# Scores of the next two heads moved right behind this couple's products with values, in the first model's attention

**Profiler page.** How to read it: one execution, slowest core, us unless ns; L and a number is a source line. 1 busy time by engine, 2 the same in 40 slices (tenths; PEclk the granted TensorE clock), 3 DMA queues, 4 the chain that set the end, 5 groups by cost and what they waited for, 6 DMA issues and landing times. The chain is left out here.

```text
span 3584.6 us, 53211 instructions
## 1 busy us (share of the span) xinstructions
PE 3518.6 (98%) x21547; PEld 2874.6 (80%) x21547; DVE 2136.5 (60%) x3001; ACT 1397.5 (39%) x1599; POOL 0.2 (0%) x4
## 2 busy tenths in 40 slices
PE   8999999999999999999999999999999999999998
PEld 6778778887877787788878778988888778878887
DVE  6888565876368885658763657653233667652233
ACT  6465433433254554334432334233222443332223
POOL 0000000000000000000000000000000000000000
PEclk9999999999999999999999999999999999999999
DMA  4222222554232222225542331132222330133321
GB/s 130 80 83 60 83 94 98 197 197 154 88 93 75 76 66 83 94 95 200 196 155 84 94 129 49 50 107 94 94 94 86 103 129 26 61 106 98 101 94 70
DMA packets 273304, 364.38 MB, mean 102 GB/s; under 512 B 22637, under 2 KB 218977, under 8 KB 271841
## 3 DMA queue, kind: packets, MB, share of 16 engines
q1 hardware_dynamic: 247856, 311.34, 27.2%
q10 hardware_dynamic: 25264, 50.43, 4.0%
HBM read 351.79 MB, written 9.96 MB: 101 GB/s over the span
## 5 line engine op out<-in xcount | busy, mean ns | idle before, releaser
L249 PE MATMUL banks<-act_hi,w_hi 128*128 128x512 f32 x4064 | 1607.8, 396 | 21.8 <-issue 6.1
L251 PE MATMUL banks<-act_hi,w_lo 128*128 128x512 f32 x4064 | 1584.4, 390 | 0.0
L250 PE MATMUL banks<-act_lo,w_hi 128*128 128x512 f32 x4064 | 1583.4, 390 | 0.0
L171 DVE TENSOR_TENSOR w_lo<-w_raw,w_hi 128x2048 fp32r<-128x2048 f32 (+1 forms) x280 | 629.1, 2247 | 637.9 <-ACT w_hi L165 633.4
L249 PEld LDWEIGHTS banks<-act_hi,w_hi 128*128 128x128 f32 x4064 | 763.3, 188 | 217.6 <-issue 46.7
L251 PEld LDWEIGHTS banks<-act_hi,w_lo 128*128 128x128 f32 x4064 | 762.5, 188 | 162.3
L250 PEld LDWEIGHTS banks<-act_lo,w_hi 128*128 128x128 f32 x4064 | 763.2, 188 | 158.8 <-issue 3.8
L165 ACT ACTIVATE w_hi<-w_raw 128x2048 fp32r<-128x2048 f32 (+1 forms) x280 | 526.5, 1881 | 909.5 <-PE banks L251 845.8
L2127 DVE SCALAR_TENSOR_TENSOR arena<-arena,small 128x512 f32<-128x512 f32 x168 | 126.3, 752 | 12.9
L249 PE MATMUL banks<-w_hi,act_hi 128*128 128x256 f32 x384 | 111.0, 289 | 3.6 <-DVE w_lo L171 3.6
L250 PE MATMUL banks<-w_lo,act_hi 128*128 128x256 f32 x384 | 109.3, 285 | 0.0
(11 more groups left out here) (388 smaller groups left out, 3385.1 us busy)
## 6 DMA issues: line engine op xcount, KB each, us to landing
w_raw<-in_w_in SPq DMA_DIRECT2D x98, 1024.0 KB, 5.5
w_raw<-in_ffn_up SPq DMA_DIRECT2D x48, 1024.0 KB, 5.4
arena<-in_ada_w ACTq DMA_DIRECT2D x24, 2048.0 KB, 8.1
w_raw<-in_w_gu SPq DMA_DIRECT2D x44, 1024.0 KB, 5.1
w_raw<-in_ffn_down SPq DMA_DIRECT2D x24, 1024.0 KB, 5.0
w_raw<-in_w_down SPq DMA_DIRECT2D x20, 1024.0 KB, 4.9
w_raw<-in_w_out SPq DMA_DIRECT2D x16, 1024.0 KB, 4.9
w_raw<-in_w_branch SPq DMA_DIRECT2D x12, 1024.0 KB, 5.0
```

The costliest lines, as they stand in the source:

```text
L171: self.core.nc.vector.tensor_tensor(view(self.lo[:, s]), view(self.raw[:, s]), view(self.hi[:, s]).bitcast(FP32), ALU.subtract)\
L249: nc.tensor.matmul(out, wh, ah, start=first, stop=False)
L250: nc.tensor.matmul(out, wh, al, start=False, stop=False)
L251: return nc.tensor.matmul(out, wl, ah, start=False, stop=last)
```

**Starting point.**

- median of 3 runs: 3583.91 us (3582.96 to 3587.26)
- profiled execution, device time: 3586.41 us
- its span, first to last instruction: 3584.6 us
- PE busy: 3518.6 us (98% of the span)
- DVE busy: 2136.5 us (60%)
- ACT busy: 1397.5 us (39%)
- mean granted TensorE clock: 0.992

**Task.**

```
att = jnp.einsum('bqhd,bqkhd->bqhk', qb.astype(f32), k_sel.astype(f32)) * (Dh ** -0.5)
keep = (idx <= qpos[None, :, None])[:, :, None, :]
p = jax.nn.softmax(jnp.where(keep, att, -jnp.inf), axis=-1)
return jnp.einsum('bqhk,bqkhd->bqhd', p, v_sel.astype(f32)).astype(q.dtype)
```

**Modification.**

`att_pe` is written anew. The parts T and V become functions (`turned_pe`, `values_pe`) with the same waits as before. The order on TensorE for a couple p was T(2p), 5 dense steps, S(p+1), T(2p+1), 5 dense steps, V(p). It becomes T(2p), 3 dense steps, T(2p+1), 3 dense steps, V(p), S(p+1), 4 dense steps. For the last couple of a tile, 6 steps are used between its parts and the next tile's scores stand behind V as before, with 8 steps instead of 4 behind them. All 48 steps of a tile remain, in the same order. The queues of ScalarE, VectorE and SyncE are the same as before, since `steps` and `made` still count 5 steps a head.

```diff
--- before.py
+++ after.py
@@ -1863,45 +1863,54 @@
                                            self.c("ident"))
             last.then_inc(yt, 1)
 
+        def turned_pe(pe, n0, h):
+
+            qt, c = order[n0], n0 * A_HEADS + h
+            pe.wait_ge(p_sum, c + 1)
+            if h:
+                pe.wait_ge(pt_ok, c)
+            elif n0:
+                pe.wait_ge(yt_ok, n0)
+            else:
+                pe.wait_ge(heads_left, 1)
+            for j in range(qt + 1):
+                last = nc.tensor.transpose(ps[:, 5, j * P:j * P + P], prob[c % 2][:, j * P:j * P + P],
+                                           self.c("ident"))
+            last.then_inc(p_t, 1)
+
+        def values_pe(pe, n0, p):
+
+            qt, c = order[n0], n0 * A_HEADS + 2 * p + 1
+            pe.wait_ge(pt_ok, c + 1)
+            if p == 0 and n0:
+                pe.wait_ge(y_left, n0)
+            elif p == 0:
+                pe.wait_ge(heads_left, 2)
+            out = ps[:, 6, p * P:p * P + P]
+            for j in range(qt + 1):
+                for e in (0, 1):
+                    values = A[:, self.AV + j, (2 * p + e) * 64:(2 * p + e + 1) * 64]
+                    last = nc.tensor.matmul(out[64 * e:64 * e + 64, :], values, prob_t[e][:, j * P:j * P + P],
+                                            start=(j == 0), stop=(j == qt))
+            last.then_inc(pt_used, 1)
+
         def att_pe(pe, n0):
 
-            qt = order[n0]
-            for h in range(A_HEADS):
-                c = n0 * A_HEADS + h
-                if h % 2 and h < A_HEADS - 1:
-                    score_pe(pe, n0, (h + 1) // 2)
-                pe.wait_ge(p_sum, c + 1)
-                if h:
-                    pe.wait_ge(pt_ok, c)
-                elif n0:
-                    pe.wait_ge(yt_ok, n0)
-                else:
-                    pe.wait_ge(heads_left, 1)
-                for j in range(qt + 1):
-                    last = nc.tensor.transpose(ps[:, 5, j * P:j * P + P], prob[c % 2][:, j * P:j * P + P],
-                                               self.c("ident"))
-                last.then_inc(p_t, 1)
-                gate_steps(pe, steps(n0, h), HEAD_STEPS)
-                if h % 2 == 0:
-                    continue
-                pe.wait_ge(pt_ok, c + 1)
-                if h > 1:
-                    pass
-                elif n0:
-                    pe.wait_ge(y_left, n0)
-                else:
-                    pe.wait_ge(heads_left, 2)
-                out = ps[:, 6, (h // 2) * P:(h // 2) * P + P]
-                for j in range(qt + 1):
-                    for e in (0, 1):
-                        values = A[:, self.AV + j, (h - 1 + e) * 64:(h + e) * 64]
-                        last = nc.tensor.matmul(out[64 * e:64 * e + 64, :], values, prob_t[e][:, j * P:j * P + P],
-                                                start=(j == 0), stop=(j == qt))
-                last.then_inc(pt_used, 1)
+            first = LEAD + n0 * TILE_STEPS
+            for p in range(A_HEADS // 2):
+                at = first + 10 * p
+                turned_pe(pe, n0, 2 * p)
+                gate_steps(pe, at, 3)
+                turned_pe(pe, n0, 2 * p + 1)
+                gate_steps(pe, at + 3, 3)
+                values_pe(pe, n0, p)
+                if p < A_HEADS // 2 - 1:
+                    score_pe(pe, n0, p + 1)
+                    gate_steps(pe, at + 6, 4)
             tail = steps(n0, A_HEADS)
             if n0 < 3:
                 score_pe(pe, n0 + 1, 0)
-            gate_steps(pe, tail, 4)
+            gate_steps(pe, tail - 4, 8)
             shares_pe(pe, n0)
             if n0 < 3:
                 gate_steps(pe, tail + 4, 4)
```

**Forecast.** TensorE was taken to bound the kernel: waits of 34.2 us over both layers, less 1.9 for cheaper changes of work, plus 6 for the clock, make 38.3 us on 3583.9, thus 3622 us, range 3608 to 3640.

**Outcome.** The kernel now needs 1.1% more time.

The changed kernel takes 3623.93 us (median of 4 runs, 3621.17 to 3624.78) against 3583.43 us of the kernel before (4 runs). The ratio is 1.011 with an interval of 1.0093 to 1.0128, so it is slower by 33 to 46 us. The forecast was 3622 us in a range of 3608 to 3640.

The account below looks back on a forecast made before the run.

Parts of the forecast that it names:

- What bounds: In the stage TensorE is always busy at full clock without waits, so any wait there lengthens the program one for one.
- Term 2: Transposes of heads 1 and 7 wait for an exponential behind ScalarE's 1.91 us rounding; 7.8 us a layer, bounds 6 to 9.
- Term 3: Transposes of heads 3 and 5 wait for VectorE's chain from the late scores; 9.3 us a layer, bounds 7 to 11.
- Term 1: On TensorE, cheaper changes between dense work and attention save 1.9 us over both layers, bounds 0 and 3.4.
- Term 4: TensorE's granted clock falls behind its longer waits; 6 us over both layers, bounds 0 and 27 us less what is hidden.
- The case without a fall of the clock: On TensorE the waits come but the clock doesn't fall; 3616 us, chance 0.30.
- half the waits: TensorE's waits are about half as large because the other two engines do work ahead; 3600 us, chance 0.10.
- hidden waits: TensorE's waits stay hidden as before and only the cheaper changes of work count; 3582 us, chance 0.05.
- The case in which the clock falls behind most waits: TensorE's clock falls behind most of the waits, which come every few us in the first tile; 3641 us, chance 0.17.

Follow-up runs that it names:

- first experiment: On the changed kernel, ScalarE takes the odd head's exponential directly behind the even head's copy, in front of the rounding of a weight slot: 3610.67 us, 1.0073.
- both moves together: On the changed kernel, odd heads' exponentials moved in front of ScalarE's rounding and VectorE's adds of a couple placed together: 3596.28 us, 1.0032.
- experiments on VectorE's queue: On the changed kernel, VectorE's add, maximum and scale of odd heads (from head 2 on) stand directly behind those of even heads: 3614.04 us, 1.0079.
- The last experiment: On the changed kernel, exponentials and adds of a couple together, rest of a weight slot one head earlier, selection rounds in other heads: 3584.62 us, 0.9997.
- the moved scores alone: Against the kernel before, the next couple's scores stand directly behind the products with values, dense steps stay 5 and 5 a couple: 3668.16 us, 1.0235.

**Why the prediction was right, point by point.**

- **What bounds.** That PE's waits lengthen the program one for one held: 38.8 us more in the stage, 40.5 in the medians. No later stage gave anything back that stands out: the part behind the second stage took 2111.9 us in the profile, and 2111.5 to 2113.9 in those of the other kernels.
- **Term 2, ScalarE.** Expected 1.3, 1.1, 0.9 and 0.65 us in front of head 1; measured 1.27, 1.07, 0.84 and 0.65, and the same in front of head 7, except 1.53 in the first tile of the first layer. Moving the exponential took them away except in front of head 7 of the first tile (first experiment), so for the seven others the rounding was the cause and not only in the row ahead. For the eighth the prediction named only half of it. It said that nothing on VectorE could make the wait less and didn't ask whether VectorE makes it too; with the exponential moved T still waited 1.52 and 1.19 us, for VectorE's scaling; only both moves together took it away, and then head 6 waits 1.0 us in its place. VectorE's and ScalarE's chains happen to end within 0.3 us of each other, so that the number for this wait was right partly by luck.
- **Term 3, VectorE.** Expected 4.3, 2.1, 1.5 and 1.4 for two tiles together; measured 4.28, 2.07, 1.29, and 0.86 + 0.39. The second tile is 0.2 smaller: S at 380.14 to T at 387.68 is 7.54 us, as worked out, but TensorE's own work in it took 6.25 and not 6.06. The experiments on VectorE's queue and on both took these waits away.
- **Term 1, changes of work.** This is the one that came out wrong in the sum: 1.9 us expected, about 0 measured. The last experiment shows the gain, 2.2 us over both layers, where no T waits. In the changed kernel it is eaten mostly by the waiting T themselves. A T that has to wait takes 0.41 us, not the 0.36 of one that follows dense work at once (320.29 to 320.70 against 316.50 to 316.86 above); 13 of them a layer are 0.65 us. I had counted every T at the lower price.
- **Term 4, clock.** Expected 6 us, measured 5.5 on PE's work: in the first layer 1.5, in the second 4.0. The choice of 3.0 less what it hides for the long wait was high in the first layer and low in the second (2.2 counted in each, 1.5 and 2.5 measured), and one of the two waits of 2.1 brought the clock down, as one in two had it; that it came out so is chance. The upper bound counted 16 waits above 1 us, while the prediction's own list has 14, as has the trace; this touches the bound alone. That the clock follows from the waits is shown by the kernels without the long ones, which stay at 1.00.
- **Rivals.** The case without a fall of the clock (3616 us) lies at the lower end of the measured interval (3617), so the times alone hardly refuse it; the windows of the trace do. The cases of half the waits and of hidden waits are refused by the timelines of both layers. The case in which the clock falls behind most waits is refused by the changed kernel and by the run whose 13 waits a layer are all short. With the moved scores alone the clock does fall often, 13 times in the two stages, but there the waits are longer.

The Trainium skill, TensorEngine Tiling (Array Packing), Key Properties, has TensorE drain at a change of mode. By that rule alone the kernel was to gain some 2 us. The last experiment agrees in size, with 2.2 us in its two stages; in the changed kernel waits of 33 us covered it. That the gain comes from the drains is not shown, since term 1 has nearly the same 1.9 us from the rows without the rule.

**What to carry to other kernels.**

When work is moved later in the queue of the engine that bounds the kernel, work out for each result how long it takes from its new start through the other queues, with everything that stands between in program order, and compare it with the work that is left in front of its use. Here each wait came out of three or four rows to within 0.25 us. Where two queues feed the same result, work out both: the later one sets the wait, and taking the other away changes little (1.53 to 1.52 us and 1.27 to 1.19 here). If an order on the bounding engine is changed, the order of the others has to be changed with it: the same queue on TensorE cost 40 us or nothing, depending on where ScalarE had its 1.9 us rounding, and where VectorE had its 2.3 us subtraction, the selection rounds and the second add of a couple.

**What the runs showed of the hardware.**

The granted clock went to its half level (1.2 GHz) behind each of four waits of 4.28 us, over the changed kernel and the first experiment, and behind three of the four waits of 2.05 to 2.08 us. With the moved scores alone it fell behind 12 of the 19 waits of 1.95 to 3.0 us and behind one of 1.6. It fell in the stage behind no wait shorter than 1.55 us in any of these kernels. The slow stretch differed: behind the same 4.28 us wait, 1.5 us were lost on PE's work in the first layer and 2.5 in the second. A wait of about 2 us on TensorE can therefore cost 1.5 us more than itself, and the same wait in the same kernel may not.

The wait of 1.99 us in front of the stage, from which the prediction took a fall, shows how open the outcome is. It stands in all nine kernels with the same work around it, and the clock fell behind it in the profiles of four of them (0.72 from 168 to 174 us) and in those of the other five it stayed at 1.00, as in the changed kernel's:

```profile
167.56 0.39 PE L249 MATMUL banks<-w_hi,act_hi 128*128 128x256 f32 x1 [1.98 <-DVE w_lo L171]
168.00:174.00 6.00, 6.00 (x53) 6.00 (x51) 5.47 (x11) 1.16 (x2) 0.00 (x0) 1.00 0.56 178
```
